# 1/rms kept in PSUM banks for the FFN norm and tile 0's final norm, the last down group's outputs by tiles, ten unread matmuls ahead of the final column sum

**Profiler page.** One profiled execution on the slowest core, in us unless ns is written; L12 is line 12 of the kernel. 1 busy time (PEld: TensorE's weight loads), 2 busy tenths in 40 slices (PEclk: granted clock), 3 DMA queues, 4 the chain that ended last, 5 costly groups with the idle time before them and its releaser, 6 DMA issues.

```text
span 2702.7 us, 38190 instructions; the slowest of 8 cores (2662.5 to 2702.7 us)
## 1 busy us (share of the span) xinstructions
PE 2604.5 (96%) x12634; PEld 1230.4 (46%) x12634; DVE 1609.8 (60%) x2524; ACT 586.1 (22%) x1136; POOL 305.5 (11%) x393
## 2 busy tenths in 40 slices
PE   6999999889999999999998999999999999999996
PEld 2455555544444444444443444444444444444442
DVE  4545333357677677678544473337678668667655
ACT  4310234331101100110354113342110110110113
POOL 2000000060000000000042000024000000000015
PEclk8889999999999999999999999999999999999998
DMA  9779996853445445545779536314535445544534
GB/s 238 108 111 163 174 206 162 179 125 71 86 73 105 81 76 97 93 74 108 169 166 255 101 68 133 117 63 80 93 70 103 82 79 90 94 86 73 105 57 148
DMA packets 67515, 308.37 MB, mean 114 GB/s; under 512 B 7552, under 2 KB 9728, under 8 KB 45312
## 3 DMA queue, kind: packets, MB, share of 16 engines
q0 software_dynamic: 40976, 243.84, 49.6%
q1 hardware_dynamic: 26352, 62.09, 7.2%
HBM read 494.68 MB, written 26.74 MB: 193 GB/s over the span
## 4 chain that ended last, share of the span: by engine, by line
PE 87%; DMA 5%; DVE 4%; issue 2%; ACT 1%; POOL 1%; DVEq 0%; ACTq 0%; POOLq 0%; SPq 0%
PE ps L964 52%; PE ps L761 18%; PE ps L782 4%; PE ps L892 4%; PE ps L915 3%; PE ps L1011 2%; PE ps L712 2%; DMA wsl<-w_o 1%; DMA wsl<-w_v 1%; DMA xst<-x 1%; PE ps L728 1%; DMA wsl<-w_u 1%; PE ps L740 1%; DVE hT L1535 1%; DVE xT L1325 1%
## 5 line engine op out<-in xcount | busy, mean ns | idle before, releaser
L964 PE MATMUL ps<-hT,wsl 128*128 128x512 bf16 x1344 | 317.5, 379 | 7.5 <-ACT ym L1237 4.9
L761 PE MATMUL ps<-hT,wsl 128*128 128x512 bf16 x1280 | 296.6, 393 | 8.7 <-DVE hT L1535 8.6
L964 PE MATMUL ps<-hT,wx 128*128 128x512 bf16 x1344 | 303.8, 379 | 0.0
L964 PE MATMUL ps<-hx,wsl 128*128 128x512 bf16 x1344 | 303.8, 379 | 0.0
L761 PE MATMUL ps<-ym,wsl 128*128 128x512 bf16 x1024 | 222.0, 379 | 0.0
L964 PE MATMUL ps<-ym,wx 128*128 128x512 bf16 x864 | 204.2, 379 | 4.0 <-DVE xT L1703 4.0
L964 PEld LDWEIGHTS ps<-hT,wsl 128*128 128x128 bf16 x1344 | 131.1, 98 | 167.5 <-issue 10.3
L761 PEld LDWEIGHTS ps<-hT,wsl 128*128 128x128 bf16 x1280 | 128.0, 101 | 172.0 <-issue 59.4
L964 PEld LDWEIGHTS ps<-hT,wx 128*128 128x128 bf16 x1344 | 131.5, 98 | 158.6
L964 PEld LDWEIGHTS ps<-hx,wsl 128*128 128x128 bf16 x1344 | 131.5, 98 | 158.6
L1052 ACT ACTIVATE hx<-xT 128x512 f32<-128x512 f32 x223 | 139.0, 625 | 156.6 <-DVE xT L1548 69.3
(11 more groups left out here) (179 smaller groups left out, 3233.7 us busy)
## 6 DMA issues: line engine op xcount, KB each, us to landing
wsl<-w_gate POOLq DMA_DIRECT2D x44, 1024.0 KB, 8.3
wsl<-w_up POOLq DMA_DIRECT2D x44, 1024.0 KB, 8.4
wsl<-w_down POOLq DMA_DIRECT2D x48, 768.0 KB, 6.4
xst<-x SPq DMA_DIRECT2D x96, 256.0 KB, 6.1
wsl<-w_out POOLq DMA_DIRECT2D x16, 1024.0 KB, 10.5
y<-xT SPq DMA_DIRECT2D x32, 512.0 KB, 8.5
xT<-x POOLq DMA_DIRECT2D x16, 512.0 KB, 33.0
wsl<-w_v POOLq DMA_DIRECT2D x8, 1024.0 KB, 15.1
```

The costliest lines, as they stand in the source:

```text
L761: m = pe.matmul(ps[:, b, :], lhsT=w[:, k, cc * 128:(cc + 1) * 128], rhs=src[:, k, :], start=(k == 0), stop=(k == KC - 1))
L964: mm = pe.matmul(ps[:, banks.bank["made", p, *what, r], :], lhsT=w[:, k, :], rhs=moving(what, m, k), start=(opens and k == 0), stop=(k == ...
```

**Starting point.**

- time, median: 2704.14 us
- fastest run: 2701.89 us
- the profiled execution's own time: 2704.24 us
- span of the profiled execution, slowest core: 2702.7 us
- span, other cores: 2662.5 to 2699.0 us
- PE busy: 2604.5 us (96%)
- DVE busy: 1609.8 us (60%)
- ACT busy: 586.1 us (22%)
- POOL busy: 305.5 us (11%)
- chain that ended last: PE 87%, DMA 5%, DVE 4%, issue 2%, ACT 1%, POOL 1%

**Computes.**

```python
h = rmsnorm(x, norm_mix_g)
proj = h @ w_in                                  # pooling mixer | spatial gating
x = x + concat([multiscale_pool(...), spatial_gating(...)]) @ w_out
h = rmsnorm(x, norm_xattn_g); m = rmsnorm(mem, norm_mem_g)
x = x + memory_cross_attention(h, m, w_q, w_k, w_v, w_o)
h = rmsnorm(x, norm_ffn_g)
x = x + (silu(h @ w_gate) * (h @ w_up)) @ w_down
y = rmsnorm(x, final_norm_g)
# rmsnorm(x, g) = x * rsqrt(mean(x*x, -1) + eps) * g
# x: (4, 4096, 2048) float32, D_FF = 5632
```

**Patch.** The Exp of the FFN norm (both tiles) and of the final norm of tile 0 writes 1/rms into the column sum's own PSUM bank, and VectorE reads it there; the bank is held out of the turn until the readers' stage is over. The last group's down outputs go through all of tile 0 and then all of tile 1, from four panels of two weight blocks each instead of eight. The squares of token rows for pass 1 come in eights behind the up panels instead of fours behind every panel. Two block operations of VectorE and the first mixing of hidden blocks move behind the second sum of the first product panel. Ten matmuls whose result is overwritten stand ahead of the last column sum.

```diff
--- before
+++ after
@@ -75,8 +75,7 @@
-AHEAD = [3, 4]
-LAST_DOWN = [tile_order(8, n) for n in AHEAD]
+LAST_OUT = [(oc // 4, t, oc) for t in range(2) for oc in range(KC)]
@@ -151,7 +150,7 @@
                 out += [("gate", f0 // 2 + i), ("up", f0 // 2 + i)]
-            out += [("down", gi, i) for i in range(8)]
+            out += [("down", gi, i) for i in range(4 if gi == LAST else 8)]
     return out
@@ -191,16 +190,27 @@
     def __init__(self, known=None):
-        self.order = []
+        self.turn = 0
+        self.holder = {}
+        self.held = set()
         self.known = known or {}
...
     def take(self, *key):
-        b = len(self.order) % 8
-        before = self.order[-8] if len(self.order) >= 8 else None
-        self.order.append(key)
+        while self.turn % 8 in self.held:
+            self.turn += 1
+        b = self.turn % 8
+        self.turn += 1
+        before = self.holder.get(b)
+        self.holder[b] = key
         self.bank[key] = b
         return b, before
+
+    def hold(self, *key):
+        self.held.add(self.bank[key])
+
+    def release(self, *key):
+        self.held.discard(self.bank[key])
@@ -381,6 +391,10 @@
         def evicted(key):
+            if key[0:2] == ("stat", "ffn"):
+                return normed.at(key[2], key[3], KC - 1)
+            if key[0:2] == ("stat", "fin") and key[3] == 0:
+                return dve_out.at("y", key[2], 0, KC - 1)
             return act_out.at(*key) if key in act_out.known else dve_out.at(*key)
@@ -627,9 +641,15 @@
                     continue
+                if what[0:2] == ("down", LAST):
+                    f0, nf = FF_GROUPS[LAST]
+                    gp.dma_start(out=wsl[s][:, :].rearrange("p (j n) -> p j n", j=2),
+                                 in_=w_down[2 * what[2]:2 * what[2] + 2, :, f0:f0 + nf, :].rearrange("j p k n -> p j (k n)")
+                                 ).then_inc(*w_land[s].tick(j))
+                    continue
                 src, n = source(what)
                 gp.dma_start(out=wsl[s][:, 0:n], in_=src).then_inc(*w_land[s].tick(j))
-                if j >= NSLOT and PANELS[BEFORE[j]] in (("vwo", 3), ("down", LAST, 7)):
+                if j >= NSLOT and PANELS[BEFORE[j]] in (("vwo", 3), ("down", LAST, 3)):
                     p = SLOT_OF[PANELS[BEFORE[j]]].index(BEFORE[j])
@@ -681,9 +701,11 @@
-            def stat(what, p, t):
+            def stat(what, p, t, hold=False):
                 b = bank("stat", what, p, t)
+                if hold:
+                    banks.hold("stat", what, p, t)
                 pe.wait_ge(*square_added(what, p, t, KC - 1))
@@ -920,7 +942,7 @@
                         if (t, oc) == pv_tail(p)[2]:
-                            stat("ffn", p, 0)
+                            stat("ffn", p, 0, hold=True)
                     if t == 1:
@@ -981,9 +1003,11 @@
                                     if (t, name, cc) == (0, "gate", 0):
-                                        stat("ffn", p, 1)
+                                        stat("ffn", p, 1, hold=True)
                                 if t == 1:
                                     close(j)
+                        for t in range(2):
+                            banks.release("stat", "ffn", p, t)
                     for what in products_of(gi) + downs_of(gi):
@@ -997,25 +1021,24 @@
                         continue
-                    for i, t in LAST_DOWN[p]:
+                    for nn, (i, t, oc) in enumerate(LAST_OUT):
                         w, j = panel(p, "down", gi, i)
-                        if t == 0:
+                        w = w[:, :].rearrange("p (j k n) -> p j k n", j=2, k=nf)
+                        if t == 0 and oc % 4 == 0:
                             landed(j)
-                        for cc in range(2):
-                            oc = 2 * i + cc
-                            b = bank("dn", p, gi, t, oc)
-                            for k in range(nf):
-                                half, q = divmod(k, nf // 2)
-                                if i == 0 and cc == 0:
-                                    pe.wait_ge(*hid_done(p, t, half, f0 // 2 + q))
-                                m = pe.matmul(ps[:, b, :], lhsT=w[:, k * PW + cc * 128:k * PW + (cc + 1) * 128],
-                                              rhs=hid(gi, t, half, q), start=(k == 0), stop=(k == nf - 1))
-                            m.then_inc(*summed.tick("dn", p, gi, t, oc))
-                            if (i, t, cc) == (8 - AHEAD[p], 1, 1):
-                                stat("fin", p, 0)
-                        if t == 1:
+                        b = bank("dn", p, gi, t, oc)
+                        for k in range(nf):
+                            half, q = divmod(k, nf // 2)
+                            if oc == 0:
+                                pe.wait_ge(*hid_done(p, t, half, f0 // 2 + q))
+                            m = pe.matmul(ps[:, b, :], lhsT=w[:, (oc % 4) // 2, k, (oc % 2) * 128:(oc % 2 + 1) * 128],
+                                          rhs=hid(gi, t, half, q), start=(k == 0), stop=(k == nf - 1))
+                        m.then_inc(*summed.tick("dn", p, gi, t, oc))
+                        if nn == 18:
+                            stat("fin", p, 0, hold=True)
+                        if t == 1 and oc % 4 == 3:
                             close(j)
-                        if p == 0 and (i, t) == (4, 1):
+                        if p == 0 and nn == 24:
                             for tt in range(2):
@@ -1023,8 +1046,11 @@
                                 m.then_inc(*summed.tick("stat", "mix", 1, tt))
+                    banks.release("stat", "fin", p, 0)
                 if p == NPASS - 1:
                     b = bank("stat", "fin", p, 1)
+                    for _ in range(10):
+                        pe.matmul(ps[:, b, :], lhsT=hT[:, 0, 0, 0:128], rhs=hT[:, 0, 0, :], start=True, stop=True)
                     pe.wait_ge(*square_added("fin", p, 1, KC - 2))
@@ -1062,7 +1088,9 @@
                 act.wait_ge(*act_out.at("stat", what, p, t))
-                act.activation(out=dst[:], in_=dst[:], func=AF.Exp, scale=-0.5).then_inc(*rstd_done.tick(what, p, t))
+                held = what == "ffn" or (what, t) == ("fin", 0)
+                act.activation(out=psum("stat", what, p, t) if held else dst[:], in_=dst[:], func=AF.Exp, scale=-0.5
+                               ).then_inc(*rstd_done.tick(what, p, t))
@@ -1215,7 +1243,7 @@
-                    for n in range(32 + 4 * nn, 36 + 4 * nn):
+                    for n in range(32 + 8 * nn, 40 + 8 * nn):
                         _, _, b, c = STAGED[n]
@@ -1238,7 +1266,7 @@
                             if p == 0 and gi == LAST:
-                                squares_of_tokens(nn)
+                                squares_of_tokens(nn // 2)
                             continue
@@ -1250,8 +1278,6 @@
                             silu(gated[3 * r], gated[3 * r], "straight", p, name, q, r)
-                        if p == 0 and gi == LAST:
-                            squares_of_tokens(nn)
                     for _, _, i in downs_of(gi):
@@ -1282,18 +1307,18 @@
                                                scale=gv[:, G_FINAL + oc:G_FINAL + oc + 1]).then_inc(*y_gain.tick(oc))
-                            if (i, t, cc) == (8 - AHEAD[p], 1, 1):
+                            if nn == 19:
                                 rstd_of("fin", p, 0)
...
                                 to_h("mix", G_MIX, 1, tt, c, xst[n % 4])
-                                if nn in (18, 19):
-                                    act.wait_ge(*summed.at("stat", "mix", 1, nn - 18))
-                                    act.activation(out=rmix[nn - 18][:], in_=psum("stat", "mix", 1, nn - 18), func=AF.Copy
-                                                   ).then_inc(*act_out.tick("stat", "mix", 1, nn - 18))
-                                    rstd_done.mark("mix", 1, nn - 18)
+                                if nn in (26, 27):
+                                    act.wait_ge(*summed.at("stat", "mix", 1, nn - 26))
+                                    act.activation(out=rmix[nn - 26][:], in_=psum("stat", "mix", 1, nn - 26), func=AF.Copy
+                                                   ).then_inc(*act_out.tick("stat", "mix", 1, nn - 26))
+                                    rstd_done.mark("mix", 1, nn - 26)
                 if p == 1:
@@ -1324,7 +1349,7 @@
                                          scalar=gv[:, G_FINAL + c:G_FINAL + c + 1],
-                                         in1=psum("stat", "fin", 1, 1) if ends else rstd[t],
+                                         in1=psum("stat", "fin", 1, 1) if ends else psum("stat", "fin", p, 0) if t == 0 else rstd[t],
                                          op0=ALU.mult, op1=ALU.mult).then_inc(*dve_out.tick("y", p, t, c))
@@ -1533,7 +1558,8 @@
```

(38 more changed lines are left out.)

**After the run.** Run time went down by 0.58%.

The changed kernel takes 2684.72 us (median of 6 runs) against 2708.51 us before (6 runs). The ratio is 0.9942, 95% interval 0.9913 to 0.997: faster by 8 to 24 us, where 33 were forecast. The medians are over all six runs each; the ratio leaves out runs in which one half of the chip took clearly longer at a lower granted clock.

A forecast was written before the change was run, and what follows sets the result against it. The prediction took TensorE, busy 96% of the span, to bound the kernel. Its terms, 8.5 + 4 + 2.6 + 8 + 4 + 6 = 33 us saved, gave 2671 us, range 2656 to 2688, with 0.94 on a change within 2%.

The forecast's parts named there:

- FFN norm, pass 0 and 1: Four normalisations per FFN norm, factor in PSUM, would run at the uncontended pace: about 8.5 us in pass 0, 4 in pass 1.
- The second sum of the first product panel ahead of two mixing operations: In the FFN's first products, the second sum moved ahead takes away waits of 1.4 and 1.2 us: 2.6 us.
- Token squares only behind up panels: In the products, most of TensorE's 4.9 us of waits for ScalarE would go: 4 us.
- The end of the kernel: Tile 0's outputs scaled earlier, not held back by GpSimd, and warm matmuls: of a 5.9 us wait, 6 us.
- The pass boundary: Down group by tiles, pass 0: most of TensorE's 9.5 us wait for GpSimd back, with the clock's dip 8 us.
- tile 0's column sum would need only the first 16 squares: Pass 0's last down group: these squares follow the x loads, so most of the 9.5 us wait returns.
- The forecast's rival priced at 2711 us: Four down slots kept until tile 1 bring w_v and earlier y stores into full DMA queues: some 40 us of boundary waits.

**Why the forecast came out too large.**

The main cause of the gain is the place of one operand. VectorE's normalisation reads a chunk from SBUF and 1/rms. With 1/rms in SBUF too, four of them took 4.15 us beside GpSimd's adds; with 1/rms in a PSUM bank they take 2.71 us. Without an add beside them the place made no difference, 4.73 and 4.70 us for seven. Put back to SBUF alone, the two stretches of the FFN norm grew from 30.4 to 37.7 us and from 30.2 to 33.6, that is 10.7 us of the 22.7 us that the kernel gained from the first gate matmul on. The Trainium skill says why on its page "SBUF — State Buffer", in the section "Who interferes with whom": a VectorE instruction with two SBUF inputs contends with a GpSimd instruction that reads SBUF, one with at most one SBUF input, outside the 2-port modes, does not. The traces agree: beside GpSimd's adds 1.04 us apiece against 0.68.

Part of this gain came by way of TensorE's clock, which the forecast had not named for the norm: with the factor in SBUF it fell to 1.2 GHz in pass 0's norm on every core, for 7 or 10 us, as TensorE waited for one normalisation after another; with the factor in PSUM it stayed at 2.4 GHz.

Point by point, measured against forecast:

- FFN norm, pass 0 and 1: 7.6 and 4.1 us gained, 8.5 and 4 forecast for moving the factor to PSUM. Right in kind and size, and shown by putting the factor back.
- The second sum of the first product panel ahead of two mixing operations: 1.4 us gained in pass 1, where nothing else changed in that stretch; 2.6 us forecast for both passes. It fits the traces; no run took it back alone.
- Token squares only behind up panels: 4 us forecast. TensorE's waits for ScalarE in these products fell from 4.9 to 0.4 us, and the products of pass 0 became 6.7 us shorter, with the second sum in it. It fits the traces; no run took it back alone.
- The end of the kernel: 6 us forecast, 5.9 gained. The forecast gave part of it to the unread matmuls. Without them the stretch took 3.5 us instead of 3.9, so they cost a little, and the gain is that of the scaling of tile 0, which runs earlier and no longer shares SBUF reads with GpSimd. Which of those two counts more was not tried.
- The pass boundary, from the first matmul of pass 0's last down group to the first projection behind pass 1's w_v matmuls: 8 us forecast from doing tile 0's outputs first, 2.9 us lost. This is the step that failed, and its 10.9 us make up the whole shortfall of 22.7 us against the 33.1 forecast.

The forecast said that tile 0's column sum would need only the first 16 squares and that therefore most of the 9.5 us that TensorE waited for GpSimd would come back. The first half held: that sum no longer waits, or by about 1 us. But only 6.4 of the 9.5 us were its wait; these two lines of the kernel before, core 3, show that 3.1 us were tile 1's column sum, which the change does not bring forward:

```profile
1432.84 2.05 PE L688 MATMUL ps<-hx,onesf 128*128 128x512 f32 x2 [6.36 <-POOL hx L585]
...
1453.31 1.10 PE L688 MATMUL ps<-hx,onesf 128*128 128x512 f32 x2 [3.13 <-POOL hx L585]
```

And the 6.4 us did not come back either. The 32 x chunks for pass 1 and the four w_v panels of 1 MB must still come in before the boundary is over. Two readers stand behind the last x chunks, the copies of the mixing sums and tile 1's squares, and TensorE waits for them instead. On the slowest core of either kernel 12.4 us of waiting stand where 9.5 stood, and 10.8 where 8.1 stood as the mean of the eight. The forecast took the wait away from its waiter and did not ask what the next waiter in the same chain of loads would be.

That the loads of w_v are the cause is shown: with only a quarter of these panels loaded the stretch took 114.0 us, TensorE's own work, instead of 128.0. Changing the order of the work did little: with the mixing sums made early the stretch took 130.6 us, the wait having moved to the column sum, and with the last three w_v panels issued late 124.8, the wait having moved to w_v itself. Loading only a quarter of x gave 122.7 us, as ScalarE still waited up to 8.0 us for an x load of 64 KB beside w_v panels.

That the boundary is even 2.9 us longer than before goes with the order of the loads. Before, the second to fourth w_v panel were issued 55 to 68 us into the stretch on the eight cores, when nearly all x loads had been issued; now the second and third come at 44 to 46 and 52 to 55 us, among the x loads. In the run with these panels issued late, the second to fourth were issued at about 60 us again, and the stretch was as long as before, 124.8 us against 125.1. The x loads also begin some 4 us later in the stretch than before; that run left this as it is, so it does not make the 2.9 us by itself.

The forecast's rival priced at 2711 us, four slots all kept until tile 1 and w_v meeting full queues, named the right place, w_v among the other loads of the boundary. As a slowdown of the whole kernel it was priced too high. That the held slots are to blame is not shown. Down panels used to stream through them while tile 0 and 1 alternated, with the queues at 0.94 and 0.98 of their time in the second and third 10 us of the stretch; now the queues run at 0.53 to 0.70 there and are full later. An earlier start of w_v into that gap was not tried.

**What to carry to other kernels.**

When a wait is removed, follow the loads behind it to their next reader: here, with the DMA queues full, fewer bytes of w_v shortened the stretch by 14 us, and the other orders tried by 3 at most. Where VectorE and GpSimd work side by side on the critical path, look for a VectorE operand that can stay in PSUM; here one moved operand gave half of the gain. Compare stretches of the traces core by core when parts that the change does not touch scatter by more than the gain.

**What the hardware showed unexpectedly.**

An x load of a quarter of its size was no faster than a whole one once w_v panels were in the queues: 64 KB landed 10.3 us after its issue, 256 KB after 10.4 (medians of one core each), where they took 1.9 and 3.2 us ahead of the w_v panels.

TensorE's clock fell to 1.2 GHz while it waited 6.1 us for a copy at the pass boundary, and the eight matmuls behind the wait took 3.36 us. It fell again in the next wait, of 4.8 us, and the column sum behind that took 2.05 us instead of 1.02. After a single wait of 1.54 us, with the ten unread matmuls left out, it did not fall (1.10 and 1.02 us). The length of the last wait alone does not decide: in the kernel before, a wait of 3.13 us was followed by a column sum of 1.10 us, and on core 3 after the change one of 2.98 us, 10 us behind another of 4.0, by one of 1.94 us.
